# A two-layer streaming encoder: projections in the order keys, queries, values, with the first attention unit's scores in front of the last projection tile

## The chip, the cores and the metric

One core of a Trainium2 chip. The time is device microseconds for one execution of the whole program. TensorE (PE) multiplies, VectorE (DVE), ScalarE (ACT) and GpSimd (POOL) do the rest, SyncE (SP) issues the weight loads. Each engine executes its own queue in order and waits on semaphores.

## What is computed

One step of an encoder over 320 rows, 256 of a prompt and 64 of a sample, width 1024, in float32. Layer 0: half SwiGLU, then differential attention (6 heads of two halves) beside attention to a memory (4 heads), output projection, half SwiGLU. A projection gives shared keys and values. Layer 1 is the same with forgetting attention (12 heads) over the shared keys. The heart of one attention:

```python
hn = rms_norm(x, p['g_attn'])
q, k, v, qm = jnp.split(hn @ p['w_in'], [SELF_WIDTH, 2 * SELF_WIDTH, 3 * SELF_WIDTH], axis=-1)
q = rms_norm(q.reshape(B, S, H_A, 2, HEAD_DIM), p['g_q'])
k = rms_norm(k.reshape(B, S, H_A, 2, HEAD_DIM), p['g_k'])
...
s = jnp.einsum('bqhcd,bkhcd->bchqk', qb, k_all).astype(f32) * SCALE + bias
pm = jax.nn.softmax(s, axis=-1)
w = pm[:, 0] - lam * pm[:, 1]
return jnp.einsum('bhqk,bkhe->bqhe', w.astype(v_all.dtype), v_all)
```

## The kernel before

Activations lie transposed, 128 features by 320 rows a tile. Every large product is made of three passes (L453 to L455) with high and low parts of both operands. Weights come in blocks of 128 x 2048; a block in slot 0 or 1 is split by ScalarE (`split_hi`, L881, once TensorE has finished the last tile that used the slot) and VectorE (`split_lo`, L1180, behind it), and serves two tiles of a projection.

The projection of layer 0 ("pa") has 20 tiles: queries 0 to 5, keys 6 to 11, memory queries 12 and 13, values 14 to 19; that of layer 1 ("pb") has 8: queries, memory queries. VectorE copies each tile out (L1256). For the norm of each head, ScalarE and GpSimd square a tile in two parts, TensorE sums them into one bank, HS (`head_stat`, L478 and L480), ScalarE and VectorE take the inverse root (`head_root`), TensorE spreads a row of it over the partitions (`head_broadcast`, L493) into one of two banks `aux`, and VectorE multiplies: keys in place (L1213), queries into the zero-padded blocks `qz` (L1220). `wait_aux` lets the broadcast number f start when f-1 uses are done. In `projection`, on every engine, the hook `after(j)` comes last of what is done for tile j; on VectorE that is after the split.

Attention goes by units: 6 of heads and 3 of memory (one for the sample, two for the prompt). For unit i TensorE does `turns_of(i)` (turns the weights: L653, or L656 for memory and forgetting units), `scores(i + 2)` (L617, L620, L626 and next lines) and `values(i)` (L670 to L681). VectorE takes `maxima`, ScalarE the exponentials, VectorE inverts the sums and scales the first bank (`invert`, L1383), GpSimd scales the second (`normalise`, L1659), both copy the turned weights (`copy_first`, `copy_second`, L1396), VectorE takes the values (`out_tile`, L1403 or L1414). All orders are written out by hand: VectorE's is in `attention`, L1428 to L1447. The six head units come first in both layers.

## Time and profile before

| | us |
|---|---|
| median of 3 runs (1364.26 to 1365.6) | 1364.91 |
| the profiled execution | 1362.81 |
| its span | 1361.0 |
| TensorE busy | 1298.8 |
| VectorE busy | 752.6 |
| ScalarE busy | 563.8 |
| GpSimd busy | 178.1 |
| mean granted clock of TensorE | 0.985 |

In the span, the projection of layer 0 lies from 281 to 365 us, its attention to 426; the projection of layer 1 from 988 to 1024, its attention to 1096. Granted clock is in shares of 2.4 GHz; 0.50 is 1.2 GHz. A matmul is pipelined, so its duration is longer than the step to the next one.

### The profile page before, as it was taken

Reading aid. Unit: us, or ns where it says so; the run is one execution under the profiler, and the core shown is the slowest. Engines: PE = TensorE matmul, PEld = TensorE weight load, DVE = VectorE, ACT = ScalarE, POOL = GpSimd, SP = SyncE. Lnnn points to the kernel's source line nnn. Section 1 sums busy time; section 2 is a strip of 40 time slices with the busy share of each in tenths; the row PEclk is TensorE's granted clock in tenths of the full one; section 3 lists DMA queues with packets and bytes.
Section 4 is the critical chain, followed back from the end, with each engine's and each line's share of the span. In section 5 each row is a group of like instructions: output and inputs, shape, how many; then the busy total and the mean of one; then the engine's idle time right before and its main releaser. Section 6 shows DMA issues by size and latency. Waiting matters only on the chain.

```text
span 1361.0 us, 22014 instructions
## 1 busy us (share of the span) xinstructions
PE 1298.8 (95%) x8593; PEld 1263.7 (93%) x8593; DVE 752.6 (55%) x1152; ACT 563.8 (41%) x799; POOL 178.1 (13%) x202
## 2 busy tenths in 40 slices
PE   6999999999898999999999989999995999999999
PEld 6999999998787999999999989999983789999998
DVE  6756565444655655554455565554445746565532
ACT  6534354353354544333354343433344535333322
POOL 3200020054013100000040000001061420000000
PEclk9999999999999999999999999999997999999999
DMA  7454454553220444443454324444441014444343
GB/s 256 148 152 152 152 164 135 197 186 124 93 90 2 154 155 154 154 167 128 151 183 153 124 96 152 154 146 148 160 156 55 6 63 155 154 147 140 128 149 123
DMA packets 39210, 187.41 MB, mean 138 GB/s; under 512 B 4304, under 2 KB 14288, under 8 KB 23920
## 3 DMA queue, kind: packets, MB, share of 16 engines
q1 hardware_dynamic: 37824, 183.38, 39.2%
q0 software_dynamic: 1184, 3.13, 1.0%
q8 instruction: 39, 0.64, 0.2%
q10 hardware_dynamic: 144, 0.11, 0.0%
q14 instruction: 19, 0.16, 0.0%
HBM read 179.70 MB, written 6.90 MB: 137 GB/s over the span
## 4 chain that ended last, share of the span: by engine, by line
PE 88%; DVE 6%; ACT 2%; issue 1%; POOL 1%; DMA 1%; SPq 0%; ACTq 0%; DVEq 0%
PE bank L453 26%; PE bank L454 25%; PE bank L455 25%; PE bank L744 1%; PE bank L626 1%; PE bank L745 1%; PE bank L746 1%; ACT whi L881 1%; DVE wlo L1180 1%; DVE qz L1220 1%; PE bank L653 1%; POOL ew L1659 1%; PE bank L656 1%; PE outs L678 1%; DMA raw<-in_w_ffn_out 1%
## 5 line engine op out<-in xcount | busy, mean ns | idle before, releaser
L453 PE MATMUL bank<-xhi,whi 128*128 128x320 f32 (+1 forms) x1760 | 550.4, 313 | 16.1 <-DVE wlo L1457 10.5
L455 PE MATMUL bank<-xhi,wlo 128*128 128x320 f32 (+1 forms) x1760 | 546.8, 311 | 0.0
L454 PE MATMUL bank<-xlo,whi 128*128 128x320 f32 (+1 forms) x1760 | 546.7, 311 | 0.0
L1180 DVE TENSOR_TENSOR wlo<-raw,whi 128x2048 fp32r<-128x2048 f32 (+1 forms) x183 | 377.8, 2064 | 249.1 <-ACT whi L881 249.0
L881 ACT ACTIVATE whi<-raw 128x2048 fp32r<-128x2048 f32 (+1 forms) x183 | 315.5, 1724 | 257.7 <-PE bank L455 249.2
L453 PEld LDWEIGHTS bank<-xhi,whi 128*128 128x128 f32 x1760 | 333.9, 190 | 20.4 <-issue 14.4
L454 PEld LDWEIGHTS bank<-xlo,whi 128*128 128x128 f32 x1760 | 334.0, 190 | 0.6 <-issue 0.2
L455 PEld LDWEIGHTS bank<-xhi,wlo 128*128 128x128 f32 x1760 | 333.8, 190 | 0.0
L453 PE MATMUL bank<-hhi,whi 128*128 128x320 f32 x704 | 219.3, 312 | 3.2 <-DVE wlo L1180 1.7
L455 PE MATMUL bank<-hhi,wlo 128*128 128x320 f32 x704 | 217.5, 309 | 0.0
L454 PE MATMUL bank<-hlo,whi 128*128 128x320 f32 x704 | 217.5, 309 | 0.0
L453 PEld LDWEIGHTS bank<-hhi,whi 128*128 128x128 f32 x704 | 132.1, 188 | 6.3 <-DVE wlo L1180 4.4
L454 PEld LDWEIGHTS bank<-hlo,whi 128*128 128x128 f32 x704 | 132.2, 188 | 0.0
L455 PEld LDWEIGHTS bank<-hhi,wlo 128*128 128x128 f32 x704 | 132.1, 188 | 0.0
L969 ACT ACTIVATE hhi<-hid 128x320 f32 (+1 forms) x88 | 40.7, 463 | 132.4 <-DVE hid L1284 132.4
L961 ACT ACTIVATE silu<-gate 128x320 f32<-128x320 f32 x88 | 40.7, 463 | 113.4 <-DVE gate L1276 113.4
L1276 DVE TENSOR_TENSOR gate<-bank,r 128x320 f32<-128x320 f32 x88 | 42.5, 487 | 79.7 <-PE bank L455 79.3
L1614 POOL TENSOR_TENSOR ssum<-ssum,sq 128x320 f32<-128x320 f32 (+1 forms) x49 | 46.1, 940 | 240.5 <-ACT sq L997 190.8
L1288 DVE TENSOR_TENSOR hlo<-hid,hhi 128x320 f32 (+1 forms) x88 | 43.8, 497 | 30.8 <-ACT hhi L969 30.8
L1611 POOL COPY ssum<-sq 128x320 f32<-128x320 f32 (+1 forms) x7 | 5.2, 736 | 422.7 <-ACT sq L997 380.7
L1281 DVE TENSOR_TENSOR up<-bank,r 128x320 f32<-128x320 f32 x88 | 42.9, 487 | 25.7 <-PE bank L455 25.7
L994 ACT ACTIVATE xhi<-x,early 128x320 fp32r<-128x320 f32 (+1 forms) x24 | 13.5, 563 | 97.9 <-DVE x L1310 97.9
(203 smaller groups left out, 1114.2 us busy)
## 6 DMA issues: line engine op xcount, KB each, us to landing
raw<-in_w_ffn_in SPq DMA_DIRECT2D x87, 1024.0 KB, 4.7
raw<-in_w_ffn_out SPq DMA_DIRECT2D x64, 704.0 KB, 4.1
raw<-in_w_in_a SPq DMA_DIRECT2D x10, 1024.0 KB, 4.7
raw<-in_w_out SPq DMA_DIRECT2D x8, 1024.0 KB, 4.7
raw<-in_w_kv SPq DMA_DIRECT2D x6, 1024.0 KB, 4.7
raw<-in_w_mkv SPq DMA_DIRECT2D x4, 1024.0 KB, 4.8
raw<-in_w_in_b SPq DMA_DIRECT2D x4, 1024.0 KB, 4.7
x<-in_xT SPq DMA_DIRECT2D x4, 320.0 KB, 5.0
```

The costliest lines, as they stand in the source:

```text
L453: mm(acc, wh, mhi(ks[q]), start=start and q == 0, stop=False)
L454: mm(acc, wh, mlo(ks[q]), start=False, stop=False)
L455: last = mm(acc, wl, mhi(ks[q]), start=False, stop=stop and q == nk - 1)
L626: last = mm(out, stationary, k[:, 0:keys], start=not fox, stop=not fox or last_of[b] == n)
L881: nc.scalar.activation(whi[slot][:, 0:size], raw[slot][:, 0:size], ACT.Copy).then_inc(hi_ready[slot], 1)
L961: nc.scalar.activation(silu[:, c, :], gate[:, c, :], ACT.Silu).then_inc(silu_out, 1)
L969: nc.scalar.activation(hhi[:, bass.ds(2 * i + c, 1), :], hid[:, c:c + 1, :], ACT.Copy).then_inc(hh_ready, 1)
L1180: tt(wlo[slot][:, 0:size], raw[slot][:, 0:size], f32(whi[slot][:, 0:size]), ALU.subtract).then_inc(lo_ready[slot], 1)
L1276: tt(gate[:, c, :], banks[c][:, 0:R], r[:], ALU.mult).then_inc(acc_free, 1)
L1281: tt(up[:, c, :], banks[2 + c][:, 0:R], r[:], ALU.mult).then_inc(acc_free, 1)
L1288: tt(hlo[:, bass.ds(2 * i + c, 1), :], hid[:, c:c + 1, :], f32(hhi[:, bass.ds(2 * i + c, 1), :]), ALU.subtract).then_inc(hl_ready, 1)
L1614: nc.gpsimd.tensor_tensor(ssum[:, 0:w], ssum[:, 0:w], sq[:, k % 2, 0:w], ALU.add).then_inc(ssum_step, 1)
```

## The change

The tiles come in another order: keys, queries, values, memory queries in layer 0; memory queries, then queries in layer 1. Statistics of the groups go to two banks in turn (`IN_MS`), and a group's broadcasts are done two by two. Before the last projection tile, TensorE does the scores of unit 0 (and in layer 0 two of the value turns). The memory queries of layer 0 and the last two query rows are finished inside the attention; in layer 1 the memory units come first, and all query rows are finished inside. The second weight split of each output projection is moved into the attention (unit 4 or 5). The buffer `ew` becomes three single ones, `turns` is loaded earlier. Indentation is cut by 12 here.

```diff
-HNORM = {"mkv0": (0, 2, 0), "mkv1": (1, 2, 2), "pa_q": (2, 6, 4), "pa_k": (3, 8, 10), "sub": (4, 6, None),
-         "kv": (5, 6, 18), "pb_q": (6, 6, 24), "pb_m": (7, 2, 30)}
+HNORM = {"mkv0": (0, 2, 0), "mkv1": (1, 2, 2), "pa_k": (2, 6, 4), "pa_q": (3, 6, 10), "pa_m": (4, 2, 16),
+         "sub": (5, 6, None), "kv": (6, 6, 18), "pb_m": (7, 2, 24), "pb_q": (8, 6, 26)}
+IN_MS = ("pa_q", "pb_m")
+HEAD_FREE = {"mkv0": 0, "mkv1": 1, "pa_k": 2, "pa_q": 2, "pa_m": 3, "sub": 5, "kv": 6, "pb_m": 7, "pb_q": 7}
...
+    return memory + heads if layer else heads + memory
...
+        if before:
+            before(j)
...
+                pe.wait_ge(aux_free, aux_by[layer][i])
...
+    def run_heads_first():
+        pe.wait_ge(acc_free, TILE0["pa"] + 20)
+        scores(1)
+        for i in range(len(units)):
+            step[0] = i
+            turns_of(i)
+            scores(i + 2)
+            if i == 0:
+                between()
+                head_broadcast("pa_q", AUX0["pa_q4"] + 1, R, [5])
+            if i == 2:
+                between()
+                head_broadcast("pa_m", AUX0["pa_m"], R)
+            if i == 8:
+                sub_rows((4, 5))
+            values(i)
+            if i == 0:
+                head_stat("pa_m", 0, R)
+                head_stat("pa_m", 1, R)
+            if i == 2:
+                sub_stats(0)
+            if 2 <= i <= 6:
+                sub_stats(i - 1)
+            if i == 7:
+                sub_rows(range(4))
+    def run_memory_first():
+        turns_of(0)
+        pe.wait_ge(acc_free, TILE0["pb"] + 8)
+        scores(1)
+        head_stat("pb_q", 4, R)
+        head_stat("pb_q", 5, R)
+        values(0)
+        scores(2)
+        turns_of(1)
+        values(1)
+        head_broadcast("pb_q", AUX0["pb_q"], R, [0, 1])
+        for i in range(2, len(units)):
+            step[0] = i
+            turns_of(i)
+            if i == 2:
+                pe.wait_ge(aux_free, AUX0["pb_q"] + 2)
+                scores(3)
+            else:
+                scores(i + 2)
+            if i in (2, 3):
+                between()
+                head_broadcast("pb_q", AUX0["pb_q"] + 2 * i - 2, R, [2 * i - 2, 2 * i - 1])
+            values(i)
+            if i == 2:
+                scores(4)
...
+def before_pa(j):
+    if j == 19:
+        pe.wait_ge(acc_free, TILE0["pa"] + 18)
+        pe.wait_ge(aux_free, AUX0["pa_q"] + 1)
+        pe.wait_ge(d_cache_a, 64)
+        scores_a(0)
+        turn_slot(AUX0["pa_v"], vT, [(v, 0, P, v * P) for v in range(4)])
+        turn_slot(AUX0["pa_v"] + 1, vT, [(v, P, P, v * P) for v in range(4)])
 def after_pa(j):
-    if 10 <= j < 16:
-        head_broadcast("pa_q", AUX0["pa_q"], R, [j - 10])
-projection("pa", R, [("pa_q", 0, 2), ("pa_k", 6, 3)], 20, after=after_pa)
-pe.wait_ge(acc_free, TILE0["pa"] + 20)
-turn_values(AUX0["pa_v"], vT, 6, V_CHUNKS)
-head_broadcast("pa_k", AUX0["pa_k"], R)
-pe.wait_ge(aux_free, AUX0["kv"])
-pe.wait_ge(d_cache_a, 64)
-attention(0)
+    if 9 <= j < 12:
+        head_broadcast("pa_k", AUX0["pa_k"] + 2 * j - 18, R, [2 * j - 18, 2 * j - 17])
+    if 15 <= j < 17:
+        head_broadcast("pa_q", AUX0["pa_q"] + 2 * j - 30, R, [2 * j - 30, 2 * j - 29])
+    if j == 19:
+        turn_slot(AUX0["pa_v"] + 2, vT, [(v, 2 * P, 64, v * P) for v in range(4)])
+        turn_slot(AUX0["pa_v"] + 3, vT, [(4 + v, c * P, P, (2 * c + v) * P) for c in range(2) for v in range(2)])
+        turn_slot(AUX0["pa_v"] + 4, vT, [(4 + v, 2 * P, 64, v * P) for v in range(2)])
+        head_broadcast("pa_q", AUX0["pa_q4"], R, [4])
+projection("pa", R, [("pa_k", 0, 2), ("pa_q", 6, 2)], 20, after=after_pa, before=before_pa)
...
-projection("pb", R, [("pb_q", 0, 1)], 8, after=decays)
-for q in range(2):
-    head_stat("pb_m", q, R)
-head_broadcast("pb_q", AUX0["pb_q"], R)
-pe.wait_ge(aux_free, AUX0["pb_m"])
-pe.wait_ge(d_cache_b, 80)
-def memory_queries():
-    head_broadcast("pb_m", AUX0["pb_m"], R)
-    pe.wait_ge(aux_free, AUX0["pb_m"] + 2)
-attention(1, memory_queries)
+def before_pb(j):
+    if j == 7:
+        pe.wait_ge(acc_free, TILE0["pb"] + 6)
+        pe.wait_ge(aux_free, AUX0["pb_m"] + 2)
+        pe.wait_ge(d_cache_b, 80)
+        scores_b(0)
+def after_pb(j):
+    decays(j)
+    if j == 5:
+        head_broadcast("pb_m", AUX0["pb_m"], R)
+projection("pb", R, [("pb_m", 0, 2), ("pb_q", 2, 2)], 8, after=after_pb, before=before_pb)
...
+    def run_heads_first():
...
+            if i == 1:
+                head_root("pa_m", R)
+            exps(i + 2, 0)
+            if i == 4:
+                split_hi(1, PAIR0["wo0"], BLK, acc_ready, TILE0["wo0"])
...
+    def run_memory_first():
+        copy_first(0)
...
+        for i in range(3, len(units)):
+            exps(i, 1)
+            exps(i + 1, 0)
+            copy_first(i)
             out_hi(i - 1)
...
+            if i == 5:
+                split_hi(1, PAIR0["wo1"], BLK, acc_ready, TILE0["wo1"])
+        out_hi(len(units) - 1)
...
-    for i in range(len(units)):
-        copy_second(i)
-        invert(i + 1, 0)
-        maxima(i + 2, 0)
...
-        invert(i + 1, 1)
-        maxima(i + 2, 1)
-        out_tile(i)
...
+    def first_maxima():
+        maxima(0, 0)
+        maxima(0, 1)
+    def run_heads_first():
+        invert(0, 0)
+        invert(0, 1)
+        f = AUX0["pa_v"]
+        take_slot(f + 2, vrow[0:64, 2, 0:512], 64, 0, 512)
+        dve.wait_ge(aux_ready, f + 4)
+        nc.vector.tensor_copy(vrow[:, 0:2, 512:768], aux[(f + 3) % 2][:, 0:512].rearrange("p (c v) -> p c v", c=2)
+                              ).then_inc(aux_free, 1)
+        take_slot(f + 4, vrow[0:64, 2, 512:768], 64, 0, 256)
+        query_tile(AUX0["pa_q4"], qk[:, 4, :], 4, "qa")
+        maxima(1, 0)
+        maxima(1, 1)
+        for i in range(len(units)):
+            copy_second(i)
+            invert(i + 1, 0)
+            maxima(i + 2, 0)
+            if i == 7:
+                head_root("sub", R)
+            invert(i + 1, 1)
+            maxima(i + 2, 1)
+            if i == 0:
+                query_tile(AUX0["pa_q4"] + 1, qk[:, 5, :], 5, "qa")
+            if i == 2:
+                for q in range(2):
+                    query_tile(AUX0["pa_m"] + q, qk[:, 12 + q, :], 6 + q, "qm0")
+            out_tile(i)
+            if i == 1:
+                head_root("pa_m", R)
+            if i == 4:
+                split_lo(1, PAIR0["wo0"], BLK)
+            if i == 7:
+                sub_scale(range(3))
+            if i == 8:
+                sub_scale(range(3, 6))
+    def run_memory_first():
+        invert(0, 0)
+        invert(0, 1)
+        copy_second(0)
+        maxima(1, 0)
+        maxima(1, 1)
+        out_tile(0)
+        invert(1, 0)
+        maxima(2, 0)
+        invert(1, 1)
+        maxima(2, 1)
+        copy_second(1)
+        head_root("pb_q", R)
+        out_tile(1)
+        dve.wait_ge(zeroed, 3)
+        for q in (0, 1):
+            query_tile(AUX0["pb_q"] + q, qk[:, q, :], q, "qb")
+        invert(2, 0)
+        invert(2, 1)
+        copy_second(2)
+        maxima(3, 0)
+        maxima(3, 1)
+        for q in (2, 3):
+            query_tile(AUX0["pb_q"] + q, qk[:, q, :], q, "qb")
+        out_tile(2)
+        for i in range(3, len(units)):
+            invert(i, 0)
+            maxima(i + 1, 0)
+            invert(i, 1)
+            maxima(i + 1, 1)
+            copy_second(i)
+            if i == 3:
+                for q in (4, 5):
+                    query_tile(AUX0["pb_q"] + q, qk[:, q, :], q, "qb")
+            out_tile(i)
+            if i == 5:
+                split_lo(1, PAIR0["wo1"], BLK)
...
+def after_pa(j):
+    if 10 <= j < 13:
+        head_scale("pa_k", AUX0["pa_k"] + 2 * j - 20, lambda k: qk[:, 6 + k, :], lambda k: hgain("ka"), R,
+                   [2 * j - 20, 2 * j - 19])
+    if 16 <= j < 18:
         dve.wait_ge(zeroed, 1)
-        query_blocks(qk[:, t, :], t if t < 6 else t - 6, hgain("qa" if t < 6 else "qm0"), aux[f % 2])
-projection("pa", R, 14, 20, lambda j: qk[:, j, :], lambda v: vT[:, v, :], {7: "pa_q", 16: "pa_k"}, True,
-           lambda j: norm_pa("pa_q", 0, [j - 11]) if 11 <= j < 17 else None)
-take_values(AUX0["pa_v"], 6, [(0, P), (P, P), (256, 64)], lambda c: vrow[:, c, :])
-norm_pa("pa_k", 6, range(8))
-split_lo(1, PAIR0["wo0"], BLK)
-attention(0, lambda: None)
+        for q in (2 * j - 32, 2 * j - 31):
+            query_tile(AUX0["pa_q"] + q, qk[:, q, :], q, "qa")
+    if j == 18:
+        maxima_a()
+        for c in range(2):
+            take_slot(AUX0["pa_v"] + c, vrow[:, c, 0:512], P, 0, 512)
+projection("pa", R, 20, tile_a, {8: "pa_k", 14: "pa_q"}, True, after_pa)
...
+def after_pb(j):
+    decays_lo(j)
+    if j == 5:
+        for q in range(2):
+            query_tile(AUX0["pb_m"] + q, qk[:, 6 + q, :], 6 + q, "qm1")
+    if j == 6:
+        maxima_b()
+projection("pb", R, 8, tile_b, {3: "pb_m"}, True, after_pb)
...
+    def run_memory_first():
+        for i in range(len(units)):
+            if 3 <= i < 6:
+                pool.wait_ge(pt_ready, u0 + i - 2)
+                clear_pads((u0 + i) % 3)
+            normalise(i)
...
+            if i >= 2:
+                out_lo(i - 2)
+        out_lo(len(units) - 2)
+        out_lo(len(units) - 1)
```

## Rows read from the trace of the kernel before

**Rows 1.** Page, part 1: engine, busy us (share of the span), instructions.

```profile
PE 1298.8 (95%) x8593; PEld 1263.7 (93%) x8593; DVE 752.6 (55%) x1152; ACT 563.8 (41%) x799; POOL 178.1 (13%) x202
```

**Rows 2.** Windows: length, busy of PE, PEld, DVE, ACT, POOL, clock, DMA, GB/s.

```profile
1029.00:1037.00 8.00, 3.99 (x7) 1.92 (x7) 6.38 (x12) 2.81 (x5) 0.59 (x3) 0.50 0.00 1
...
1051.00:1061.00 10.00, 7.76 (x31) 6.64 (x32) 4.43 (x24) 3.89 (x15) 3.34 (x4) 0.59 0.31 107
...
1061.00:1076.00 15.00, 15.00 (x98) 12.74 (x97) 11.90 (x56) 9.50 (x37) 7.10 (x9) 1.00 0.00 1
```

**Rows 3.** Timeline, TensorE, layer 0's projection: start, duration, line, tiles [idle before <- releaser].

```profile
307.67 0.31 PE L478 MATMUL outs<-hsq_hi,select 128*128 128x320 f32 x1
...
311.48 0.31 PE L478 MATMUL outs<-hsq_hi,select 128*128 128x320 f32 x1
...
333.82 0.38 PE L493 MATMUL bank<-rs,select 64*128 64x320 f32 x1 [1.51 <-DVE qz L1220]
...
336.31 0.47 PE L453 MATMUL bank<-xhi,whi 128*128 128x320 f32 x1
```

**Rows 4.** Timeline, the weight split and a query tile behind it.

```profile
340.23 1.90 ACT L881 ACTIVATE whi<-raw 128x2048 fp32r<-128x2048 f32 x1
...
342.17 2.29 DVE L1180 TENSOR_TENSOR wlo<-raw,whi 128x2048 fp32r<-128x2048 f32 x1 [2.18 <-ACT whi L881]
...
344.38 1.10 DVE L1220 SCALAR_TENSOR_TENSOR qz<-qk,early,bank 64x320 f32<-64x320 f32 x2
```

**Rows 5.** Timeline, the first head root: its start and its last step.

```profile
314.03 1.28 ACT L907 ACT_TABLE_LOAD   x1
...
318.70 0.48 DVE L1208 TENSOR_TENSOR rs<-rt,rs 32x320 fp32r<-32x320 f32 x1
```

**Rows 6.** Timeline, TensorE: last tile of layer 0, first turn, later scores and values.

```profile
364.62 0.31 PE L455 MATMUL bank<-xhi,wlo 128*128 128x320 f32 x1
...
382.02 2.00 PE L653 MATMUL bank<-dg,ew 128*128 128x64 f32 x16 [0.67 <-POOL dg L1652]
...
388.40 1.42 PE L626 MATMUL bank<-qk,qz 128*128 128x64 f32 x8
...
390.05 0.65 PE L678 MATMUL outs<-pt,vrow 128*128 128x256 f32 x2
```

**Rows 7.** Timeline, TensorE, layer 1: last statistics, first turn, first output matmul.

```profile
1020.21 0.42 PE L480 MATMUL outs<-hsq_lo,select 128*128 128x320 f32 x1 [1.15 <-POOL hsq_lo L1629]
...
1026.79 0.41 PE L478 MATMUL outs<-hsq_hi,select 128*128 128x320 f32 x1 [2.66 <-DVE rs L1208]
...
1051.78 1.09 PE L656 MATMUL bank<-early,ew 128*128 128x128 f32 x4 [5.36 <-issue]
...
1096.18 0.71 PE L744 MATMUL bank<-mixhi,whi 128*128 128x320 f32 x1
```

**Rows 8.** Timeline, TensorE, VectorE and GpSimd: one forgetting unit at full clock.

```profile
1070.40 1.12 PE L656 MATMUL bank<-early,ew 128*128 128x128 f32 x8
...
1071.27 0.42 PE L617 MATMUL bank<-dec,select 128*128 128x384 f32 x1
...
1073.32 1.08 PE L678 MATMUL outs<-pt,vrow 128*128 128x512 f32 x2
...
1075.11 1.18 PE L656 MATMUL bank<-early,ew 128*128 128x128 f32 x8
...
1072.43 0.68 DVE L1383 TENSOR_SCALAR ew<-ew,rc 128x64 f32<-128x64 f32 x3
...
1075.31 0.99 DVE L1414 COPY qk<-outs 64x320 f32<-64x320 f32 x2 [0.89 <-PE outs L681]
...
1073.91 1.67 POOL L1659 TENSOR_SCALAR ew<-ew,rc 128x256 f32<-128x256 f32 x2 [2.27 <-DVE rc L1375]
```

**Rows 9.** Timeline, TensorE: scores of a forgetting unit after a long wait, and values.

```profile
1055.09 0.67 PE L617 MATMUL bank<-dec,select 128*128 128x384 f32 x1
...
1059.02 1.18 PE L678 MATMUL outs<-pt,vrow 128*128 128x512 f32 x2
```

More of the change, by code:

```diff
@@ L115, in attention_units @@
 def attention_units(layer):
-    units = []
+    heads, memory = [], []
     for t in range(6):
         if layer == 0:
-            units.append(dict(kind="diff", tile=t, q=[t] * 5, segs=CHUNKED,
+            heads.append(dict(kind="diff", tile=t, q=[t] * 5, segs=CHUNKED,
                               turn=[(0, 0, 0), (128, 1, 64), (256, 2, 128), (384, 2, 256),
@@ L490, in head_broadcast, with turn_slot @@
                 pe.wait_ge(hr_ready, idx + 1)
-                for j in range(s_n) if tiles is None else tiles:
-                    wait_aux(f0 + j)
-                    mm(aux[(f0 + j) % 2][:, 0:w], pair_of(j)[0:64], rs[:, 0:w], start=True, stop=True
+                for n, j in enumerate(range(s_n) if tiles is None else tiles):
+                    wait_aux(f0 + n)
+                    mm(aux[(f0 + n) % 2][:, 0:w], pair_of(j)[0:64], rs[:, 0:w], start=True, stop=True
                        ).then_inc(aux_ready, 1)
+            def turn_slot(f, src, blocks):
+                wait_aux(f)
+                for v, lo, n, at in blocks:
+                    last = nc.tensor.transpose(aux[f % 2][0:n, at:at + P], src[:, v, lo:lo + n], ident[:])
+                last.then_inc(aux_ready, 1)
             def turn_values(f0, src, tiles, chunks):
@@ L500, in turn_values, with projection @@
                     for v0 in range(0, tiles, 4):
-                        wait_aux(f)
-                        for v in range(v0, min(v0 + 4, tiles)):
-                            last = nc.tensor.transpose(aux[f % 2][0:n, (v - v0) * P:(v - v0 + 1) * P],
-                                                       src[:, v, lo:lo + n], ident[:])
-                        last.then_inc(aux_ready, 1)
+                        turn_slot(f, src, [(v, lo, n, (v - v0) * P) for v in range(v0, min(v0 + 4, tiles))])
                         f += 1
                 return f
-            def projection(stage, w, groups, tiles, xin=(xhi, xlo), norm_at=0, after=None):
+            def projection(stage, w, groups, tiles, xin=(xhi, xlo), norm_at=0, after=None, before=None):
                 n0, t0, x0 = PAIR0[stage], TILE0[stage], XN0[stage]
                 for j in range(tiles):
+                    if before:
+                        before(j)
                     pair, slot, col = j // 4, (j // 2) % 2, j % 2
@@ L596, in ffn_out, with attention @@
                         body(i, False)
-            def attention(layer, after_first=None):
+            def attention(layer):
                 units, u0 = UNITS[layer], NU * layer
@@ L634, in turns_of @@
                     unit, u = units[i], u0 + i
-                    e, whole = u % 3, u - 6
+                    diff = unit["kind"] == "diff"
                     for n, (at, b, to) in enumerate(unit["turn"]):
@@ L702, in sub_rows, with between @@
                            rs[:, 0:R], start=True, stop=True).then_inc(sub_row, 1)
-                scores(0)
-                scores(1)
-                if after_first:
-                    after_first()
-                for i in range(len(units)):
-                    turns_of(i)
-                    scores(i + 2)
-                    if layer == 0 and i == 8:
-                        sub_rows((4, 5))
-                    values(i)
-                    if layer == 0 and 1 <= i <= 6:
-                        sub_stats(i - 1)
-                    if layer == 0 and i == 7:
-                        sub_rows(range(4))
+                def between():
+                    pe.wait_ge(pt_first, u0 + step[0] + 1)
+                    pe.wait_ge(pt_second, u0 + step[0] + 1)
@@ L719, in mix_out @@
+                return scores, run_memory_first if layer else run_heads_first
             def mix_out(stage, layer):
                 n0, t0 = PAIR0[stage], TILE0[stage]
+                order = [6, 7, 0, 1, 2, 3, 4, 5] if layer else range(KD)
                 def mixed(k):
-                    if k >= 6:
-                        pe.wait_ge(mix_lo, 9 * layer + k - 4)
+                    if layer == 0 and k < 6:
+                        pe.wait_ge(sub_lo, k + 1)
                     elif layer == 0:
-                        pe.wait_ge(sub_lo, k + 1)
+                        pe.wait_ge(mix_lo, k - 4)
@@ L738, in mix_out @@
                     acc = banks[(t0 + j) % 4][:, 0:R]
-                    for n, k in enumerate(range(KD)):
+                    for n, k in enumerate(order):
                         if j == 0:
@@ L1063, in sub_tiles_hi, with first_exps @@
                         nc.scalar.activation(mixhi[:, t, :], out_tile_of(t), ACT.Copy).then_inc(sub_hi, 1)
[L1065 to L1076 removed]
+                def first_exps():
+                    exps(0, 0)
+                    exps(0, 1)
```

337 lines of the change are left out of this document (170 added, 167 removed).

## Prediction

> **What bounds the kernel now.** I read the page first: TensorE has matmuls in flight for 95% of the span [rows 1], so nothing gets shorter unless TensorE waits less or runs less at the low clock. The windows come next: at the start of layer 1's attention the granted clock sinks to 0.50 and 0.59 [rows 2]. Then the timelines of each engine over the same stretches show who is late. A wait costs twice here. Before the broadcast at 333.82 TensorE stood 1.51 us, and soon after it the matmuls run 0.47 us long, 0.27 apart, where they are 0.15 apart otherwise [rows 3]; 13 of them do, so such a stretch costs about 1.6 us more. That is the drop of TensorE from 2.4 to 1.2 GHz. The longest holes are from the last projection tile to the first turn of weights: 364.93 to 382.02 us in layer 0 [rows 6], 1024.1 to 1051.78 in layer 1 [rows 7]. The change aims at both. I take it in order of TensorE's queue, since that queue sets the end.
>
> **Layer 0, projection.** A tile is 3.81 less two statistics matmuls, 3.52 us [rows 3]; 20 stay 20. Taken off: the statistics of two tiles (0.6) and the three waits of the old order (1.51 of them in rows 3; with its twin at 345.6 and one of 0.28, 3.3), with one low stretch (1.6): 5.5 us. Added are ten broadcasts for six (4 x 0.4 = 1.6, by the 0.38 of rows 3) and, in front of tile 19, scores of unit 0 (1.65, by rows 6) with eight transposes (1.2 at 0.15 each): 4.5 us. The price lies in the waits. Before, TensorE broadcast one row per tile and VectorE had a whole tile to use it. Now two broadcasts come after each tile, two bank halves hold them, and the pair n may start only when VectorE has used pair n-1, which stands in VectorE's code behind the *same* tile. Step by step, from the end of the tile named:
> - Tile 9: the root of the keys is now taken at tile 8, a square later. From ScalarE's table load to VectorE's last step it is 5.15 us [rows 5]; it can start 1.45 after tile 8 and ends 6.6 after it, while TensorE comes 4.1 after it: wait 2.5.
> - Tile 10: VectorE copies the tile (0.5) and scales (0.55) before the next broadcast goes: wait 1.0 in all.
> - Tile 11: between VectorE's copy and its scaling stands the split of the weights. ScalarE rounds them in 1.90 once the tile has released the slot, VectorE subtracts in 2.29 and only then scales [rows 4]: 1.95 + 2.3 + 0.55 = 4.8 us after the tile, less 0.3 of statistics, and 0.2 for the second: wait 4.7.
> - Tile 16: copy 0.5 and a query tile of 1.1 [rows 4] before the third broadcast, another 1.1 before the fourth, less the third's own 0.4 beneath it, with 0.3 for the releases: wait 2.6.
> - In front of tile 19 the last two query tiles are behind the split of tile 17 and hold the turned values by 0.8.
>
> Together 11.6 us, all in the open: TensorE executes in order and the next tile is behind the broadcast. I count a low stretch for the three long ones, 3 x 1.6 = 4.8 (none: 0; all five: 8). The projection: -5.5 + 4.5 + 11.6 + 4.8 = **+15.4**.
>
> **Layer 0, transition.** After tile 19 there remain the copy, two small reciprocals, three value copies (0.7, 0.7, 0.35) and one query tile (1.1) on VectorE, with TensorE's scores of unit 1 beneath: 4.4 us to the first turn where it was 17.1 [rows 6]: **-12.7**. The split that stood there on VectorE is moved to unit 4.
>
> **Layer 0, attention.** One broadcast and two statistics (1.0) come in unit 0. In units 1 to 3, two more broadcasts (0.8), a root with its table load on ScalarE (2.75) and VectorE (2.2), and two query tiles (2.25) between maxima and the next turn: VectorE is late by 1.9 at unit 3. In unit 4 ScalarE's rounding and VectorE's subtraction (1.9 + 2.3) stand in front of the copy of unit 5; VectorE has room for about half: 1.5. Less 0.1 for units that start at the full clock: **+4.3**; bounds 0, if the other queues take it all, and 8, if each adds in full. Layer 0: **+7.0**.
>
> **Layer 1, projection.** The first statistics, one tile behind, had waited (2.3 us), the last too (1.15, 1.4 with what follows) [rows 7]: -3.7. In front of tile 7 TensorE now waits for both memory query tiles, and those are behind the split of tile 5. Walked by the same terms: VectorE ends the memory root and the decays at 1013.3 and the late copies at 1014.3, ScalarE rounds until 1016.2, VectorE subtracts until 1018.5 and makes the queries until 1020.8; TensorE stands there from 1017.5: wait 3.4, a low stretch 1.6, the scores of the sample's memory unit 1.1, two broadcasts with their wait 1.05. **+3.4**: tile 7 ends at 1027.5.
>
> **Layer 1, three memory units.** These go through a new hand-written order with the head root and four query tiles in it. Walking all queues at full clock, I get turns of units 1 and 2 at 1034.9 and 1044.9, of the first forgetting unit at 1054.5: 27.0 us after the last tile, for 27.7 before [rows 7]. Two waits of 2 to 3 us lie in it, so 3 us for the low clock: **+2.3**.
>
> **Layer 1, six forgetting units.** Here I expect most of the loss, and it comes of an order nobody would look for in the title. Before, VectorE's queue per unit was: copy turned weights, invert and scale unit i+1, maxima of i+2, *then* wait for values of i and take them. TensorE, done with values of i, found unit i+1 scaled; a unit is 4.7 us, from one turn to the next (1070.40 to 1075.11), with no hole [rows 8]. Now the loop is: invert unit i, maxima of i+1, copy, take values of i. Inverting unit i is behind taking unit i-1, which waits for the end of TensorE's values. So from that end: taking 0.99 and 0.1 of release; reciprocal and scaling 0.9 (first half may turn); maxima of three chunks 0.7, a reciprocal and the way to GpSimd 0.4 and its scaling 1.67 (second half may turn); transposes 0.5; scores 2.05; values 1.8 to 1.95 [rows 8]. Sum 9.4 us. The maxima that are now one unit less ahead don't bind. VectorE's second query pair (2.25) is beneath unit 3's values. Starting at 1054.5: 8.1 for unit 3, three of 9.4, 2.3 for the weight split now behind unit 5's taking, and two units of 8.0 without scores (the copy 0.7 shows instead): 54.6 us. Before it took 44.4 from the first forgetting turn to the first matmul of the output projection [rows 7], three memory units included: +10.2.
>
> The low clock adds. Of 9.4 us TensorE would work 4.6 in full clock. In 1029 to 1037 it was busy half the time and the clock was 0.50; in 1051 to 1061, behind a hole of 5.4, 0.59 [rows 2]. The scores of the first forgetting unit took 3.93 there (1055.09 to 1059.02) [rows 9] and 2.05 at full clock [rows 8]. I take that 1.9 and 0.4 for the turns, 2.3 a unit, for the four units with scores and 2 each for the last two: 13.2. Bounds: 0, and, with values at half speed too, 23. Sum **+23.4**.
>
> A rule of the Trainium skill weighs here ("TensorE: Matmul & The Clock Gate", Part 4: PE-mode transpose): the clock gate is said not to count a transpose as work. By it the half turn between the two holes would not help, and the hole would be one of 4.8 us in every unit. The stretch 1061 to 1076, with eight transposes in each unit, stood at 1.00 [rows 2], which neither bears it out nor excludes it, since the rest there was dense. It stands as the rival "low throughout".
>
> **Moved at no cost.** The load of the turning matrix leaves GpSimd's queue for an earlier place, where GpSimd only waits; so do the pad clears, now one buffer at a time. Uncovered, they are under 1 us. SyncE's fourth block of each output projection is issued only after the moved split, some 30 us later in layer 0, and the stores of keys and values behind it, yet the block is used by the seventh output tile, 21 us after the projection begins. Nobody waits.
>
> **Sum.** 15.4 - 12.7 + 4.3 + 3.4 + 2.3 + 23.4 = +36.1 us. The profiled execution took 1362.81 (span 1361.0 and 1.8 around it), so 1398.9; the median of the three is 2.1 above it, so 1401. I give 1400.
>
> **Rivals.**
> - *Full clock* (chance 0.16): the holes come, but the clock stays at 2.4 GHz, as it did after the second wait of 1.5 us. Take off 13.2, 3, 1.6 and 4.8: +13.5, 1378 us. For: the clock forgave one of two waits. Against: rows 2.
> - *Low throughout* (0.18): as above, values and turns at half speed in all nine units of layer 1: up to 10 us more: 1411.
> - *Projection waits are hidden* (0.08): VectorE scales before the split lets it, or TensorE is not held; 11.6 and 4.8 go: 1384. Against: the old 1.51 is the same mechanism with one tile of slack.
> - *The loop keeps its pace; faster* (0.06): if VectorE reaches the inversion of unit i before values of i-1 end, the period stays 4.7 and six units take 28 us from 1054.5, ending at 1082.5 instead of 1096.2. With layer 0's +7.0 that is -6.7: 1358. It decides at one point: whether taking the values stands before the inversion in VectorE's queue; by the diff it does. For: the transition gain of 12.7 is real, and then nothing eats it in layer 1.
> - *The forecast* (0.52): 1400, its own range 1388 to 1409.
>
> **Range and chances.** 1378 to 1412 leaves out the fast rival and the ends of the others, some 0.15. A measurement tells 0.2%, 2.7 us, from no change. Faster 0.06, within 0.01, slower 0.93.
>
> **What would show it.** Right: TensorE waits on VectorE's key scaling after tile 11 of nearly 5 us; the last tile of layer 0's projection some 15 us later, the first turn 4 to 5 us behind it; forgetting units 9 to 12 us apart, with TensorE waiting first for VectorE's scaling and then for GpSimd's; granted clock near 0.6 to 0.8 in 1030 to 1120. Wrong: forgetting units 5 us apart. If layer 0's tiles run without waits, my reading of the two bank halves is wrong.

## The result and the profile after

The changed kernel takes 1392.5 us, the median of four runs (1390.79 to 1395.1). The kernel before, run beside it, took 1365.1 (1364.26 to 1365.6). The ratio is 1.0209, with a 95% interval of 1.0196 to 1.0222: slower by 27 us. The forecast was 1400 with a range of 1378 to 1412. The profiled execution is one of 1392.94 us with a span of 1391.1, so it lies 30.1 us above the profiled one of before. The table below adds up these two, stretch by stretch.

The page of the changed kernel: part 1, and from part 2 TensorE's busy share and its clock in 40 slices of 34.8 us.

```profile
PE 1310.9 (94%) x8593; PEld 1272.3 (91%) x8593; DVE 754.7 (54%) x1156; ACT 563.2 (40%) x801; POOL 179.9 (13%) x213
...
PE   6999999997898999999999999999977589999998
...
PEclk9999999999999999999999999999997789999999
```

TensorE has the same 8593 matmuls as in [rows 1], yet it is busy 12 us longer while the span is 30 us longer. The rest is idle time. Both show at one place, between 1008 and 1148 us: the busy share falls to 5 tenths there and the clock to 7. Once more, from 313 to 348 us, the busy share alone falls, to 7 tenths. The windows tell it more exactly (columns as in rows 2):

```profile
284.00:383.00 99.00, 87.19 (x551) 83.24 (x550) 51.01 (x79) 36.23 (x48) 38.84 (x35) 0.95 0.33 117
...
1028.00:1057.00 29.00, 20.49 (x87) 15.66 (x86) 13.85 (x51) 10.48 (x32) 6.81 (x11) 0.74 0.00 1
1057.00:1090.00 33.00, 22.76 (x99) 18.43 (x100) 16.60 (x66) 10.61 (x39) 7.76 (x15) 0.81 0.00 0
1090.00:1124.00 34.00, 19.53 (x71) 14.06 (x70) 12.66 (x45) 8.96 (x31) 8.35 (x10) 0.70 0.09 31
```

In layer 1's attention TensorE works 62.8 of 96 us, at a clock of 0.70 to 0.81. Before, only the start of this attention was that slow, and the clock was back at 1.00 by 1061 [rows 2].

What TensorE stood for, first in layer 0's projection (284 to 383), then in layer 1's attention (1028 to 1126). The columns are the sum in us, how often, and the longest:

```profile
PE bank L508 <- DVE qk L1332: 5.5, 2, 4.6
PE bank L508 <- DVE rs L1327: 2.5, 1, 2.5
PE bank L508 <- DVE qz L1339: 2.4, 2, 1.7
PE bank L515 <- DVE qz L1339: 0.8, 2, 0.5
...
PE bank L679 <- DVE ew L1507: 16.6, 8, 4.2
PE bank L679 <- POOL ew L1839: 14.1, 9, 2.1
```

L508 is the head broadcast, L515 the turn of values, L679 the turn of weights. L1332 is VectorE scaling the keys, L1327 its root's last step, L1339 a query tile, L1507 its scaling of weights; L1839 is GpSimd's scaling. The waits of L515 (0.30 and 0.48 us) stand in front of tile 19.

**The projection of layer 0**, TensorE's timeline after tiles 9, 10, 11 and 16, then what follows tile 19, and the first turn. Two matmuls of the weights follow the third wait, to show their spacing:

```profile
324.31 0.56 PE L508 MATMUL bank<-rs,select 64*128 64x320 f32 x2 [2.48 <-DVE rs L1327]
...
329.72 0.78 PE L508 MATMUL bank<-rs,select 64*128 64x320 f32 x2 [0.84 <-DVE qk L1332]
...
339.15 1.00 PE L508 MATMUL bank<-rs,select 64*128 64x320 f32 x2 [4.64 <-DVE qk L1332]
...
340.78 0.47 PE L469 MATMUL bank<-xhi,wlo 128*128 128x320 f32 x1
341.05 0.47 PE L467 MATMUL bank<-xhi,whi 128*128 128x320 f32 x1
...
362.61 0.38 PE L508 MATMUL bank<-rs,select 64*128 64x320 f32 x1 [1.69 <-DVE qz L1339]
363.66 0.41 PE L508 MATMUL bank<-rs,select 64*128 64x320 f32 x1 [0.67 <-DVE qz L1339]
...
379.89 1.04 PE L515 MATMUL bank<-early,vT 128*64 128x128 f32 x8
...
384.05 1.95 PE L676 MATMUL bank<-dg,ew 128*128 128x64 f32 x16
```

From 340.08, 14 matmuls follow at 0.27 us where 0.147 is usual, 1.8 us too much, and 14 more from 364.0, 1.6 us. After the waits of 2.48 and 0.84 there is no such stretch. The long wait is VectorE's queue after tile 11: copy, then the split, and only then the scaling that TensorE waits for.

```profile
334.25 0.49 DVE L1380 TENSOR_TENSOR qk<-bank,r 128x320 f32<-128x320 f32 x1 [4.22 <-PE bank L469]
336.26 2.29 DVE L1301 TENSOR_TENSOR wlo<-raw,whi 128x2048 fp32r<-128x2048 f32 x1 [1.51 <-ACT whi L971]
338.46 1.00 DVE L1332 SCALAR_TENSOR_TENSOR qk<-qk,early,bank 128x320 f32<-128x320 f32 x2
```

**A forgetting unit of layer 1**, at 1.2 GHz for most of its length, answers to rows 8. TensorE's turns come in halves, each behind a hole; below them what VectorE and GpSimd do in the two holes.

```profile
1073.08 0.66 PE L679 MATMUL bank<-early,ew 128*128 128x128 f32 x4 [2.21 <-DVE ew L1507]
1075.68 1.12 PE L679 MATMUL bank<-early,ew 128*128 128x128 f32 x4 [1.94 <-POOL ew L1839]
1076.44 0.67 PE L637 MATMUL bank<-dec,select 128*128 128x384 f32 x1
...
1080.37 1.48 PE L701 MATMUL outs<-pt,vrow 128*128 128x512 f32 x2
...
1084.73 0.67 PE L679 MATMUL bank<-early,ew 128*128 128x128 f32 x4 [2.00 <-DVE ew L1507]
1087.34 0.66 PE L679 MATMUL bank<-early,ew 128*128 128x128 f32 x4 [1.94 <-POOL ew L1839]
...
1082.77 0.99 DVE L1538 COPY qk<-outs 64x320 f32<-64x320 f32 x2 [5.25 <-PE outs L704]
1083.79 0.18 DVE L1499 RECIPROCAL rc<-sm 128x3 f32<-128x3 f32 x1
1084.00 0.68 DVE L1507 TENSOR_SCALAR ew<-ew,rc 128x64 f32<-128x64 f32 x3
...
1085.61 1.67 POOL L1839 TENSOR_SCALAR ew<-ew,rc 128x256 f32<-128x256 f32 x2 [9.04 <-DVE rc L1499]
```

A unit lasts 11.65 us here (1073.08 to 1084.73), where it was 4.7. VectorE takes the values at 1082.77, as soon as TensorE has made them, and only behind that inverts the sums of the *next* unit. TensorE has nothing else to do until 1084.73, and again until GpSimd's half at 1087.34. Behind the second hole the scores run at the low clock: 3.93 us (1076.44 to 1080.37) for 2.05.

The stretches, in us added (borders from the two traces):

| stretch | forecast | measured |
|---|---|---|
| layer 0, projection, to the end of tile 19 | +15.4 | +12.7 |
| layer 0, last tile to first turn | -12.7 | -12.9 |
| layer 0, attention from its first turn | +4.3 | +3.8 |
| layer 1, projection | +3.4 | +2.7 |
| layer 1, memory units | +2.3 | +2.9 |
| layer 1, six forgetting units | +23.4 | +19.8 |
| sum | +36.1 | +29.0 |

The first line is 379.89 less the 364.93 of before, less 2.27 by which the profiled execution was already late when the projection began; of those, 1.5 are gone again before layer 1's projection. About 1.0 of the 2.27 is there by the fourth wait for weights, which ends at 17.35 us for 16.37 before, and 1.0 more comes with the wait for a weight split that ends at 273.63 (2.72 us for 1.73); the cause of either is open. The last line runs from the turn at 1061.69 to the first output matmul at 1125.86, 64.2 us for the 44.4 that all nine units took before [rows 7].

### The profile page after: what moved, and what is told of

Its sections match the earlier page's. It is cut to its first block, busy times and chain, and to the rows that moved or that the text cites. A ratio compares the mean times of both kernels' runs of the same rounds, so it can differ in the third digit from the quotient of the medians.

```text
span 1391.1 us, 22033 instructions
## 1 busy us (share of the span) xinstructions
PE 1310.9 (94%) x8593; PEld 1272.3 (91%) x8593; DVE 754.7 (54%) x1156; ACT 563.2 (40%) x801; POOL 179.9 (13%) x213
## 4 chain that ended last, share of the span: by engine, by line
PE 85%; DVE 6%; ACT 3%; issue 2%; POOL 2%; DMA 1%; SPq 1%; ACTq 0%; DVEq 0%; POOLq 0%
PE bank L467 25%; PE bank L468 25%; PE bank L469 25%; DVE wlo L1301 2%; ACT whi L971 1%; POOL ew L1839 1%; PE bank L814 1%; PE bank L816 1%; PE bank L815 1%; PE bank L646 1%; DVE qz L1339 1%; PE bank L679 1%; PE outs L701 1%; DMA raw<-in_w_ffn_out 1%; PE bank L676 1%
## 5 line engine op out<-in xcount | busy, mean ns | idle before, releaser
L1126 ACT ACTIVATE ew<-ew,nb 128x256 f32<-128x256 f32 (+3 forms) x80 | 35.1, 440 | 43.6 <-DVE nb L1487 43.6
```

Of the source, the lines that this page charges most:

```text
L1126: last = nc.scalar.activation(v, v, ACT.Exp, bias=nb[:, u % 2, n:n + 1], scale=-1.0, accum_out=sm[:, u % 2, n:n + 1])
```

## The experiments

Ratios are to the kernel before, run on the same chip; what a run differs from the changed kernel by is the difference of the ratios, times 1363 us.

**The loss in layer 1: the order of VectorE's queue.** The first kernel takes back that order alone (with it the maxima come one unit earlier again); the fourth puts it alone into the kernel before.

```
 (e1, changed kernel)                       (e4, kernel before, layer 1)
+  invert(3,*), maxima(4,*)                    copy_second(i)
   out_tile(2)                              +  out_tile(i)
   for i in range(3, len(units)):              invert(i + 1, 0)
-      invert(i, 0);  maxima(i + 1, 0)         maxima(i + 2, 0)
-      invert(i, 1);  maxima(i + 1, 1)         invert(i + 1, 1)
       copy_second(i)                          maxima(i + 2, 1)
+      invert(i + 1, 0); maxima(i + 2, 0)   -  out_tile(i)
+      invert(i + 1, 1); maxima(i + 2, 1)
       out_tile(i)
```

> The changed kernel with one thing taken back: in layer 1's forgetting units VectorE again inverts and scales unit i+1, and takes the maxima of i+2, before it waits for the values of unit i. Everything else stays. Theory (the loss is the order of VectorE's queue, and the low clock follows from the holes it makes): TensorE's waits on L1507 and on GpSimd's L1839 all but vanish in the six units, the period goes from 11 us back to about 5, the granted clock over them to near 1.00; the first forgetting turn to the output projection takes some 33 us where it took 64, so 28 to 33 us less than the changed kernel: 1360 to 1365 us. Rival 'GpSimd's half and ScalarE's later exponentials hold the unit': the second half of each unit is still late by 1 to 2 us, the period is 7 to 8 and the time about 1375. Rival 'the low clock comes of the memory units and stays': TensorE has no holes, but the clock is still about 0.6 to 0.75, the period is 8 and the time 1375 to 1380.

Measured: 1361.1 us, ratio 0.9985 (0.9975 to 0.9996), 30.5 us less than the changed kernel. Its turns of units in layer 1, and the window over the first of them:

```profile
1060.98 0.61 PE L679 MATMUL bank<-early,ew 128*128 128x128 f32 x4
1063.25 0.66 PE L679 MATMUL bank<-early,ew 128*128 128x128 f32 x4 [1.66 <-POOL ew L1843]
1069.12 1.07 PE L679 MATMUL bank<-early,ew 128*128 128x128 f32 x8 [0.82 <-POOL ew L1817]
1073.79 0.38 PE L679 MATMUL bank<-early,ew 128*128 128x128 f32 x2
...
1094.62 0.39 PE L814 MATMUL bank<-mixhi,whi 128*128 128x320 f32 x1
...
1057.00:1090.00 33.00, 27.13 (x157) 21.32 (x156) 26.72 (x108) 18.39 (x65) 14.98 (x22) 1.00 0.09 33
```

From the first forgetting turn to the output projection it is 33.6 us (64.2 in the changed kernel), units 4 to 6 start 4.7 and 4.8 apart (8.1 before them and 6.8 behind), no turn waits for VectorE, and the clock is at 1.00 from 1057 on, right behind the memory units, where it is 0.80 (0.74 in the changed kernel). So the rival that the low clock stays falls. GpSimd's rival holds in part: its halves are still late by 0.7 to 1.7 us in four units, 4.7 us together, and a fifth unit waits 0.82 for GpSimd's clearing of a buffer.

> The kernel before, with one thing taken over from the change: in layer 1 VectorE waits for and takes the values of unit i before it inverts and scales unit i+1. Nothing else is changed. Theory: eight gaps between units (three of memory, then forgetting ones) grow from 4.7 to about 9.4 us at full clock, 11 at the low one that follows: first turn to the output projection from 44.4 to 85 to 95 us, so 40 to 50 us slower than before, about 1410. Rival 'the order alone costs little, the changed kernel's loss in layer 1 needs the exponentials and the pads in their new places as well': under 15 us slower, below 1380.

Measured: 1406.6 us, ratio 1.0308 (1.0290 to 1.0326): +42 us. Its layer 1 starts as in [rows 7], with the same hole of 5.36, and then every unit has the two holes:

```profile
1065.68 0.66 PE L656 MATMUL bank<-early,ew 128*128 128x128 f32 x4 [2.01 <-DVE ew L1383]
1068.28 0.99 PE L656 MATMUL bank<-early,ew 128*128 128x128 f32 x4 [1.93 <-POOL ew L1662]
1076.34 0.66 PE L656 MATMUL bank<-early,ew 128*128 128x128 f32 x4 [2.00 <-DVE ew L1383]
```

One moved call does more harm than the whole change did: all eight steps between the nine units pay for it here, and nothing is won elsewhere. Together e1 and e4 show that this order is the cause of the loss in the forgetting units: taking it back makes the changed kernel 30.5 us faster, and putting it in makes the kernel before 42 slower without anything else of the change. What e1 leaves is GpSimd's 5.5 us of waits.

**Holes or clock?** In e5 every order and wait stays, but TensorE is given work to do in the holes (those of the second and third memory unit too):

```
+ def fill(i, n):              # units from the second on, layer 1
+     for _ in range(n):
+         mm(aux[1][:, 256:512], selq[:, 0:P], hsq_hi[:, 0, 0:256], start=True, stop=True)
  ...
+     fill(i, 10)
      pe.wait_ge(w_first, u - 5)      # and again ahead of w_second
```

> The changed kernel with idle TensorE time filled: in layer 1, from the second unit on, ten matmuls of 256 columns on old data go into a part of the turning bank that is not in use yet, in front of each of the two waits of a unit's turns (the results are overwritten by the turns). Every wait and every order stays. It separates the holes from the low clock that they bring. Theory (VectorE's and GpSimd's chain makes holes of 2.0 and 1.9 us per unit, and the clock sinks because of them): the fillers take 1.1 us a hole at full clock and hide in it; the granted clock over 1057 to 1124 is near 1.00 where it was 0.75, the scores take 2.05 us again instead of 3.9, a unit about 9 instead of 11, so 10 to 14 us less than the changed kernel, 1379 to 1383 us. Rival 'the clock has nothing to do with the holes' : the clock stays at 0.75, the fillers take 2.1 us a hole, the time is within 2 us of the changed kernel or up to 8 above it. Rival 'the period is VectorE's chain alone and TensorE's clock doesn't enter it': the clock is 1.00 and the period still 11.

Measured: 1379.6 us, ratio 1.0112 (1.0095 to 1.0129), 13.2 us less than the changed kernel, with more work in it. The window over its first forgetting units, and one unit:

```profile
1057.00:1090.00 33.00, 26.77 (x178) 23.01 (x176) 18.92 (x67) 11.40 (x39) 7.74 (x15) 1.00 0.01 1
...
1069.78 0.66 PE L689 MATMUL bank<-early,ew 128*128 128x128 f32 x4 [0.48 <-DVE ew L1517]
1070.19 1.44 PE L656 MATMUL bank<-hsq_hi,select 128*128 128x256 f32 x10
...
1074.84 1.08 PE L711 MATMUL outs<-pt,vrow 128*128 128x512 f32 x2
...
1078.80 0.66 PE L689 MATMUL bank<-early,ew 128*128 128x128 f32 x4 [0.81 <-DVE ew L1517]
```

A unit takes 9.0 us (1069.78 to 1078.80), scores 2.05 (1072.79 to 1074.84); the six units take 52.1 (1060.60 to 1112.67), nearly all of it at full clock. So there are three values for the same six units: 33.6 with neither this order nor the low clock (e1), 52.1 with the order at full clock (e5), 64.2 with both (the changed kernel). The order costs 52.1 - 33.6 = 18.5 us in holes alone, and the low clock behind them 64.2 - 52.1 = 12.1 more; by the medians of the whole kernels it is 17.3 and 13.2. The low clock is about two fifths of the loss. (The 44.4 us of before are no measure of the holes, since they hold three memory units besides the six.)

**The waits of the projection.** e2 puts the use of a pair ahead of the split, in VectorE's projection:

```
      tt(dst(j), banks[(t0 + j) % 4][:, 0:w], r[:, 0:w], ALU.mult)
+     if after and j not in roots_at:
+         after(j)
      if col == 1 and not (late_split and j == tiles - 1) and ...:
          split_lo(slot, n0 + pair + 1, ...)
```

> The changed kernel with VectorE's scaling of a pair of heads put ahead of the subtraction of the next weights, in both attention projections. Theory (the two halves of the bank are held by the split that stands in front of the scaling): the wait after tile 11 of layer 0, 4.64 us, falls to about 1.0; those after tile 9 (2.5) and 16 (1.7 + 0.7) stay; in layer 1 the stand in front of tile 7, 3.1 us, falls below 1; no new wait for weights, since the split has a tile of slack. With one low stretch less in each layer: 6 to 9 us less than the changed kernel, 1384 to 1387 us. Rival 'the split is then late and the next product waits for its weights instead': waits on wlo appear of about the same length, and the time is within 2 us of the changed kernel.

Measured: 1384.9 us, ratio 1.0156 (1.0139 to 1.0173), 7.2 us less. TensorE's waits, layer 0's projection:

```profile
PE bank L508 <- DVE rs L1327: 2.5, 1, 2.5
PE bank L508 <- DVE qz L1339: 2.4, 2, 1.7
PE bank L508 <- DVE qk L1332: 1.7, 2, 0.8
```

The 4.64 is 0.8; in layer 1 the wait of 3.1 in front of tile 7 is gone; no wait for weights has come. The low stretch behind the wait after tile 11 is gone, but another now follows the wait of 2.48, which had none in the changed kernel's trace: 20 matmuls at 0.27 from 322.05 on, 2.6 us too much. That need not be the work of the edit: e1 and e5, whose code is the changed kernel's up to layer 1, have a stretch there too in their traces (11 and 21 matmuls).

e9 asks about that wait itself; its only edit is the key 8 that becomes 7 in the table of roots, for ScalarE and VectorE.

```
- {8: "pa_k", 14: "pa_q"}
+ {7: "pa_k", 14: "pa_q"}
```

> The changed kernel with the root of the keys taken at tile 7 instead of tile 8 on ScalarE and VectorE, nothing else. The statistics of the last key tile stand behind tile 7 on TensorE, so their sum is there by then. Theory (the wait of 2.48 us in front of the first key broadcast is a root that stands one tile too late in two queues, and not its length): that wait goes, the others (0.84, 4.64) stay, 2.5 us less than the changed kernel, up to 4 with what the clock does. Rival (the root, 5.15 us, holds up ScalarE's rounding and VectorE's split of tiles 7 and 9 in turn): a wait for weights appears at tile 10 and the time is within 1 us of the changed kernel.

Measured: 1388.2 us, ratio 1.0187 (1.0173 to 1.0201), 3.0 us less; the two intervals overlap by a little, so its size is uncertain. In the trace the wait for L1327 is gone, of the two for L1332 one is 4.64 as before and the other 1.35 where it was 0.84, and none for weights came. So the wait was one of place: the same root, one tile earlier in two queues, holds nobody up. The low stretches were one of 21 matmuls (2.7 us) where there had been two of 14.

**Both, and further.** e3 is e1 and e2 together, with ScalarE's exponentials of the second bank back ahead of its copy in layer 1.

> Both edits together, and ScalarE's exponentials of the second bank also back in front of its copy of the turned weights, in layer 1. If the two losses are separate and add: 1392.5 less about 30 less about 7.5, so 1352 to 1358 us, below the kernel before (1365). If GpSimd's half still holds the forgetting units, 1365 to 1370.

Measured: 1351.3 us, ratio 0.9906 (0.9889 to 0.9923), 41 us less than the changed kernel and 13 less than the one before, just below the 1352 to 1358 that I expected. The two losses add: 30.5 and 7.2 make 37.7, and the exponentials, which e1 had not moved, may be the rest, with GpSimd's late halves down from 4.7 to 2.3 us in the trace; they were not tried alone. e6 gives the keys' root its tile (broadcasts after tiles 10 to 12) and lets VectorE use a pair at the tile that broadcasts it:

```
  (TensorE)  -  if 9 <= j < 12:      +  if 10 <= j < 13:        # keys, VectorE has 10 to 12 already
  (VectorE)  -  if 16 <= j < 18:     +  if 15 <= j < 17:        # queries, TensorE has 15 and 16
```

> The kernel of e3 with two moves in layer 0's projection: the key broadcasts come after tiles 10, 11 and 12 instead of 9, 10 and 11, and VectorE uses keys and queries at the tile after which they were broadcast, not one tile later. Theory (of the waits left, 2.5 us is the keys' root that is one tile short, the rest are pairs whose use stands behind the next tile's copy): the waits on L508, 6.6 us together, go to below 1, and with them two or three low stretches of 1.6: 7 to 11 us less than e3, 1340 to 1344 us. Rival 'the waits are kept by VectorE's load (queries 2.25 and a split 2.29 per slot)': waits for wlo or the accumulators appear at tiles 16 to 18, 2 to 4 us together, and the time is 1345 to 1348.

Measured: 1340.4 us, ratio 0.9839 (0.9822 to 0.9855), 9 us less than e3. In the windows the clock over 284 to 383 is 1.00, with 97.2 of 99 us busy; there is no wait of VectorE's scaling or queries left, nor one for weights.

e7 mends layer 1's memory units in the same spirit: on VectorE `head_root("pb_q")` ahead of `copy_second(1)`, and `invert(2, *)` ahead of `out_tile(1)`; on TensorE the first two query broadcasts ahead of `values(1)`, and `scores(4)` ahead of `values(2)`.

> e6 with the order of layer 1's memory units mended: the head root ahead of the copy of unit 1, the first two query broadcasts ahead of values of unit 1, VectorE's inversion of unit 2 ahead of taking unit 1, and the second forgetting scores ahead of values of unit 2. In e3 TensorE stood 3.25 us before the turns of unit 2 (VectorE: taking 0.9, queries 2.25, inversion 0.8, all behind the end of values) and ran 1028 to 1057 at a clock of 0.65. Theory: the 3.25 falls below 1.5, the 1.29 before the second half of unit 3 goes, the clock in that window rises above 0.8: 3 to 7 us less than e6, about 1337. Rival: copy of unit 1 behind the root, and GpSimd's halves, take the gain back: within 2 us of e6.

Measured: 1334.6 us, ratio 0.9793 (0.9776 to 0.9809), 6.3 us less than e6. From the first turn to the output projection layer 1's attention takes 56.9 us (1007.62 to 1064.53), for 61.5 in e6 (1010.16 to 1071.70). The hole of 3.59 before the turns of unit 2 is gone; of the rival it is true that the copy of unit 1 now holds the broadcast, by 1.7 us, and that GpSimd's clearing of its buffers holds two of the forgetting units, by 2.2 us together. Its windows, layer 0's projection and a stretch of layer 1's attention:

```profile
284.00:383.00 99.00, 97.58 (x660) 93.22 (x658) 64.34 (x140) 47.04 (x95) 41.09 (x46) 1.00 0.32 112
...
1028.00:1057.00 29.00, 24.45 (x143) 19.36 (x142) 24.95 (x102) 17.48 (x65) 11.74 (x20) 1.00 0.10 32
```

This kernel is 2.1% faster than the one before and 4.1% faster than the changed one. So the idea of the change was sound; the queues around it were not yet.

**How much do the early scores bring?** e8 leaves the value turns in front of layer 0's last tile and puts the scores of unit 0, with maxima and exponentials, back behind it.

```
  before_pa(19):  -  scores_a(0)            after_pa(19):  +  scores_a(0)          (TensorE)
  after_pa(18):   -  maxima_a()             after_pa(19):  +  maxima_a()           (VectorE)
  before tile 19: -  exps_a()               after tile 19: +  exps_a()             (ScalarE)
```

> The changed kernel with the scores of layer 0's first unit, their maxima and their exponentials put back behind the last projection tile (the value turns stay in front of it). It asks how much of the 12.7 us won between the last tile and the first turn comes from the scores' early place, and how much from having keys and values done during the projection. Walked with the rows of the changed kernel: the last tile ends 1.65 us sooner, the scores end 1.65 behind it, maxima and exponentials of both banks 2.9 later, three value copies (1.7) and a query tile (1.1) follow on VectorE, and the first turn stands some 8.3 us behind the last tile where it stood 4.25: 2.5 us more in all, up to 4.3 with a low stretch after the hole. Theory (the early scores bring about 3 of the 12.7, the rest is the order of keys, queries and values): 2.5 to 4.3 us slower than the changed kernel. Rival (the early scores are most of it): 8 us or more slower. Rival (nothing, the value copies hold the turn anyway): within 1 us.

Measured: 1399.5 us, ratio 1.0259 (1.0245 to 1.0273), 6.8 us more than the changed kernel: above the 2.5 to 4.3 I expected, and near the 8 of the first rival. The trace is of the slowest of the six executions, 1407.8 us, 8 above the median. It shows two steps that failed:

```profile
374.65 0.63 PE L515 MATMUL bank<-early,vT 128*128 128x128 f32 x4 [1.98 <-DVE qz L1339]
...
379.72 1.36 PE L646 MATMUL bank<-qk,qz 128*128 128x64 f32 x8
...
384.47 0.64 PE L515 MATMUL bank<-early,vT 128*64 128x128 f32 x2 [2.12 <-DVE vrow L1346]
...
385.69 2.72 PE L646 MATMUL bank<-qk,qz 128*128 128x64 f32 x8
...
388.95 3.62 PE L676 MATMUL bank<-dg,ew 128*128 128x64 f32 x16
...
392.36 2.66 PE L646 MATMUL bank<-qk,qz 128*128 128x64 f32 x8
```

The last tile does not end 1.65 us sooner but at 379.7, as in the changed kernel (the broadcast after tile 11 stands at the same time in both): the scores had filled the wait for the last query tiles, which is now 1.98 where it was 0.30. And the hole of 2.12 is followed by scores of 2.72 us for 1.47 and a first turn of 3.62 for 1.95. The first turn is 4.9 us later. Behind it the matmuls stay slow until 408 us, and the first matmul of the output projection comes at 445.10 where it was 431.45: 8.8 us more are lost within the attention. So in this execution the late scores cost 13.7 us, 4.9 of them ahead of the first turn; at the median they cost 6.8 in all, and how those divide no trace shows. Of the 12.9 us between the last tile and the first turn, then, at most about 5 hang on the early scores (1.8 of them are low clock again), and the order of keys, queries and values brings at least some 8. What the two banks of statistics bring by themselves was not tried: in one bank the queries' statistics would stand behind the keys' root.

## Why the prediction was right

The sign, the place and the mechanism were right; the sum was 7 us too high, nearly all of it in two terms that were each put too high, so the agreement doesn't come of errors that cancel.

- **Forgetting units, +23.4 for +19.8.** The point on which the fast rival hung, whether taking the values stands before the inversion in VectorE's queue, is what e1 and e4 turned over, for -30 and +42 us. The sum of 9.4 us for a unit at full clock is 9.0 in e5 (the terms as written add up to 9.1 to 9.3). The six units at full clock were put at 54.6 and take 52.1 there, the low clock at 13.2 for 12.1. What was mis-sized is the last unit: it was given 10.0 us, the 8.0 of the unit before it and 2 of low clock, and takes 6.90, for no take and inversion of a further unit stand between it and the output projection. That is 3.1 of the 3.6. The scores took 3.3 to 3.9 us in all four units that have them, as forecast; the values of the last two units, which I had kept at full speed, ran slow (2.04 for a first pair that takes 1.08).
- **Projection of layer 0, +15.4 for +12.7.** The five waits were put at 2.5, 1.0, 4.7, 2.6 and 0.8; they are 2.48, 0.84, 4.64, 2.36 (in two parts) and 0.78: 11.1 for 11.6. Of low stretches three of 1.6 were counted and two came in this trace, 3.4 us for 4.8; in e1 and e5, the same code up to layer 1, three came, of 4.6 and 6.6 us together. So this part of the difference is chance of the execution. The remaining 0.8 I can't place.
- **Transition, -12.7 for -12.9.** Right in sum. That up to 5 of it hang on the early scores I had not seen; the prediction called the scores a cost of 1.65 us, and e8 shows that they lay under a wait.
- **Layer 0's attention, +4.3 for +3.8.** The turns of its units lose 1.1 us from unit 0 to 1 (1.0 forecast) and 1.9 from unit 1 to 3 (1.9); from there to the output projection it is 0.8, where the weight split was put at 1.5.
- **Layer 1's projection, +3.4 for +2.7.** TensorE stands 3.1 us in front of tile 7, the 3.4 forecast.
- **Memory units, +2.3 for +2.9.** The waits are there: 2.15, 3.25 and 0.88 us.
- **The rivals.** *Full clock* is refuted by the windows (0.70 to 0.81) and priced by e5, which makes it happen: 13 us, near the 13.2 taken off for the units. *Low throughout* is not what the trace shows: turns and scores switch between both levels within a unit. *Projection waits are hidden* falls with the rows above. The moves counted at nothing cost nothing that shows in a wait of the changed kernel. Where VectorE is faster, the pad clears do show: 0.8 us in e1, 2.2 in e7.
- **The clock rule.** By the Trainium skill ("TensorE: Matmul & The Clock Gate", Part 4: PE-mode transpose) a transpose does not count as TensorE work for the clock gate in the way that a product does. The half turn between the two holes ran at either level, 0.66 or 1.12 us in the changed kernel, so the rule is neither borne out nor refuted here. In e5 there were real matmuls in the holes and the clock stayed high, but no run has transposes alone in them.

## What to carry to other kernels

When a step that produces for the next unit shares a queue with a step that consumes this unit's result, put the producer first: one moved call turned a unit of 4.7 us into one of 10 to 12. Price a hole on TensorE at more than its length; here the low clock behind the holes added about two thirds of what they cost at full clock (12.1 on 18.5 us). And if a good idea comes out slower, read which engine waits for whom before giving it up: a few reorderings of queues turned 2.1% slower into 2.1% faster.

## What the hardware showed

- Whether a low stretch follows a wait is not fixed by that wait. The 2.48 us in front of the first key broadcast has none behind it in the changed kernel, 20 slow matmuls in e2 and 11 in e8, and 11 and 21 in e1 and e5, which run the same code there. The 1.69 and 0.67 after tile 16 have 14 behind them in the changed kernel and none in e9. A stretch in this projection was 11 to 21 matmuls at 0.27 us, 1.4 to 2.7 us; e6 and e7, with no wait over half a microsecond there, have none. One trace of a kernel is therefore no measure of its low stretches.
- Filling a hole can pay although nothing useful is computed: 160 extra matmuls made the kernel 13 us faster.
- The low clock can outlast the hole by far while TensorE is never idle: in e8's trace, behind 2.12 us of waiting, the granted clock was 0.50 from 391 to 403 us, with matmuls in flight the whole time, and the matmuls were back at full speed only at 408. The same attention in the changed kernel, begun behind waits of 0.42 and 0.28 us, stood at 1.00. This is one execution.
